# Filter layers 1 and 2 during the first eight tiles of x, one root for them, and weights in column blocks

## The diff under test

- Layers 1 and 2 of the network (steps 0 to 3) run ahead of the first transpose; the squares of tiles 0 to 7 stand between them on ScalarE. One root and one reciprocal serve tiles 0 to 7; tiles 8 to 15 keep one for each pair.
- Steps 4 and 5 (layer 3) follow tile 11 on TensorE and the last tiles on the others; steps 6 and 7 follow the first u projection. The first words of layer 3 are copied by a function of their own.
- The order of the parameter loads changes: zT goes first on the queue of x, all network weights are waited for ahead of step 0, biases and taps follow x. The load of w4 moves from behind tile 1 to behind tile 6 and the skip row from the end to behind tile 3. GpSimd makes the skip row first, then the w4 sums, the load of the u weights and the words.
- In the first quarter ScalarE centres the third projection ahead of evacuating the fourth, and VectorE evacuates all 16 filter chunks behind the convolution of the third.
- w_in, w_hyena_out, w_pool_out and w_out lie in DRAM as blocks of 128 columns, [block, partition, 1024], and the weight tiles in SBUF have the block ahead of the row chunk.

```diff
-    win_d = din("w_in", [D, 8192])
+    win_d = din("w_in", [64, 128, D])
...
-    win_v = win_d.rearrange("(j p) n -> p j n", p=128)
...
+    win_v, who_v, wpo_v, wout_v = (w.rearrange("b p k -> p b k") for w in (win_d, who_d, wpo_d, wout_d))
...
-        wu = AR[:, A_B:A_B + 4096].rearrange("p (w j n) -> p w j n", w=2, j=8)
-        wx = PW[:, 0:4096].rearrange("p (w j n) -> p w j n", w=2, j=8)
+        wu = AR[:, A_B:A_B + 4096].rearrange("p (w b j n) -> p w b j n", w=2, b=2, j=8)
+        wx = PW[:, 0:4096].rearrange("p (w b j n) -> p w b j n", w=2, b=2, j=8)
...
+            e.dma_start(out=zT[0:66, :], in_=zT_d).then_inc(ld_f1, 16)
             for a in range(16):
                 e.dma_start(out=xs(a), in_=x_d[a * 128:(a + 1) * 128, :]).then_inc(ld_x[a], 16)
-                if a == 1:
+                if a == 3:
+                    e.dma_start(out=dsf[0:65, :], in_=hd_d.partition_broadcast(65)[:, 0, :]).then_inc(ld_d, 16)
+                if a == 6:
                     e.dma_start(out=w4, in_=fw4_d).then_inc(ld_w4, 16)
-            e.dma_start(out=dsf[0:65, :], in_=hd_d.partition_broadcast(65)[:, 0, :]).then_inc(ld_d, 16)
+            for o, i in ((bin_sb, bin_d), (cw_sb, cw_d), (cb_sb, cb_d), (negt_sb, negt_d), (pbs_sb, pbs_d)):
+                e.dma_start(out=o[:, :], in_=i).then_inc(ld_par, 16)
...
-                    e.wait_ge(ld_f1, 48)
-                if fs == 2:
-                    e.wait_ge(ld_par, 144)
+                    e.wait_ge(ld_f1, 80)
                 if li > 0:
...
             def transpose_x(a):
                 if a == 0:
-                    e.wait_ge(ld_par, 144)
+                    e.wait_ge(ld_n, 32)
...
-                    group(bank(r), [(wu[:, w, j, cc * 128:(cc + 1) * 128], hTr[:, j, r])
+                    group(bank(r), [(wu[:, w, cc, j, :], hTr[:, j, r])
                                     for j in range(8)]).then_inc(u_mm, 1)
...
-            filt(0)
-            filt(1)
+            for fs in range(4):
+                filt(fs)
             for a in range(16):
                 transpose_x(a)
-                if a == 13:
-                    filt(2)
-                    filt(3)
+                if a == 11:
+                    filt(4)
+                    filt(5)
 
             for q in range(4):
                 if q == 0:
                     u_proj(0, 0, 0)
-                    filt(4)
-                    filt(5)
-                    u_proj(0, 0, 1)
                     filt(6)
                     filt(7)
+                    u_proj(0, 0, 1)
                     u_proj(0, 1, 0)
                     u_proj(0, 1, 1)
...
-                if li == 2:
-
-                    e.wait_ge(f_sin, fs + 1)
-                    e.activation(out=HA[0:64, ts], in_=hC[0:64, ts], func=AF.Copy).then_inc(h_hi, 1)
-                    e.activation(out=HB[64:128, ts], in_=hC[64:128, ts], func=AF.Copy).then_inc(h_hi, 1)
+
+            def first_words(tb):
+                ts = slice(tb * 512, (tb + 1) * 512)
+                e.wait_ge(f_sin, tb + 5)
+                e.activation(out=HA[0:64, ts], in_=hC[0:64, ts], func=AF.Copy).then_inc(h_hi, 1)
+                e.activation(out=HB[64:128, ts], in_=hC[64:128, ts], func=AF.Copy).then_inc(h_hi, 1)
 
...
+            def std(a, b):
+                e.wait_ge(x_sq, b)
+                if a == 0:
                     e.wait_ge(eps_ok, 1)
-                e.activation(out=rs_sb[:, 2 * p:2 * p + 2], in_=ss_sb[:, 2 * p:2 * p + 2], func=AF.Sqrt, bias=epsc[:, 0:1],
+                e.activation(out=rs_sb[:, a:b], in_=ss_sb[:, a:b], func=AF.Sqrt, bias=epsc[:, 0:1],
                              scale=1.0 / D).then_inc(x_std, 1)
 
 
             def norm(a):
-                e.wait_ge(x_rstd, a // 2 + 1)
+                e.wait_ge(x_rstd, max(a // 2 - 2, 1))
                 if a >= 4:
                     e.wait_ge(x_tr, a - 3)
                 e.activation(out=xn(a), in_=xs(a), func=AF.Copy, scale=rs_sb[:, a:a + 1]).then_inc(x_na, 1)
 
-            for o, i in ((fb_sb, fb_d), (fw1_sb[0:66, :], fw1_d), (zT[0:66, :], zT_d)):
+            for o, i in ((ident, ident_d), (gn_sb, gn_d)):
+                e.dma_start(out=o[:, :], in_=i).then_inc(ld_n, 16)
+            for o, i in ((fw1_sb[0:66, :], fw1_d), (fb_sb, fb_d), (fw2_sb, fw2_d), (fw3_sb, fw3_d)):
                 e.dma_start(out=o[:, :], in_=i).then_inc(ld_f1, 16)
-            for o, i in ((ident, ident_d), (gn_sb, gn_d), (fw2_sb, fw2_d), (fw3_sb, fw3_d), (bin_sb, bin_d), (cw_sb, cw_d),
-                         (cb_sb, cb_d), (negt_sb, negt_d), (pbs_sb, pbs_d)):
-                e.dma_start(out=o[:, :], in_=i).then_inc(ld_par, 16)
+            square(0)
+            square(1)
             filt_arg(0)
             filt_arg(1)
-            square(0)
-            square(1)
+            square(2)
+            square(3)
             filt_sin(0)
             filt_sin(1)
-            for p in range(8):
-                std(p)
-                if p + 1 < 8:
-                    square(2 * p + 2)
-                    square(2 * p + 3)
-                norm(2 * p + 1)
+            square(4)
+            square(5)
             filt_arg(2)
             filt_arg(3)
+            square(6)
+            square(7)
             filt_sin(2)
             filt_sin(3)
-            e.wait_ge(ld_par, 144)
+            std(0, 8)
+            norm(1)
+            norm(3)
+            for p in range(4, 8):
+                square(2 * p)
+                square(2 * p + 1)
+                std(2 * p, 2 * p + 2)
+                norm(2 * p - 3)
+            filt_arg(4)
+            filt_arg(5)
+            norm(13)
+            norm(15)
+            filt_sin(4)
+            first_words(0)
+            filt_sin(5)
+            first_words(1)
+            e.wait_ge(ld_par, 80)
...
                     u_evac(0, 0, 0)
-                    filt_arg(4)
-                    filt_arg(5)
+                    e.wait_ge(st_w, 16)
                     u_center(0, 0, 0)
-                    filt_sin(4)
-                    filt_sin(5)
-                    u_evac(0, 0, 1)
                     filt_arg(6)
                     filt_arg(7)
+                    filt_sin(6)
+                    first_words(2)
+                    filt_sin(7)
+                    first_words(3)
+                    u_evac(0, 0, 1)
                     u_center(0, 0, 1)
-                    filt_sin(6)
-                    filt_sin(7)
                     u_evac(0, 1, 0)
                     for ch in range(8):
                         decay(0, ch)
+                    u_center(0, 1, 0)
                     u_evac(0, 1, 1)
-                    u_center(0, 1, 0)
                     for ch in range(8, 16):
                         decay(0, ch)
                     u_center(0, 1, 1)
...
-            def rstd(p):
-                e.wait_ge(x_std, p + 1)
-                e.reciprocal(out=rs_sb[:, 2 * p:2 * p + 2], in_=rs_sb[:, 2 * p:2 * p + 2]).then_inc(x_rstd, 1)
+            def rstd(a, b):
+                e.wait_ge(x_std, max(a // 2 - 2, 1))
+                e.reciprocal(out=rs_sb[:, a:b], in_=rs_sb[:, a:b]).then_inc(x_rstd, 1)
...
-            filt(0)
-            filt(1)
-            e.wait_ge(ld_par, 144)
-            e.tensor_tensor(out=bsc_sb[:, :], in0=pbs_sb[:, 0:8], in1=pbs_sb[:, 8:16], op=ALU.mult).then_inc(p_bs, 1)
+            for fs in range(4):
+                filt(fs)
+            e.wait_ge(ld_n, 32)
+            rstd(0, 8)
             for p in range(8):
-                rstd(p)
+                if p >= 4:
+                    rstd(2 * p, 2 * p + 2)
                 norm(2 * p)
                 if p:
                     gain(2 * p - 2)
                     gain(2 * p - 1)
             gain(14)
             gain(15)
-            filt(2)
-            filt(3)
             filt(4)
             filt(5)
+            e.wait_ge(ld_par, 80)
+            e.tensor_tensor(out=bsc_sb[:, :], in0=pbs_sb[:, 0:8], in1=pbs_sb[:, 8:16], op=ALU.mult).then_inc(p_bs, 1)
...
                     u_conv(0, 0, 1)
-                    for ch in range(8):
-                        filter_evac(0, ch)
                     u_product(0, 0)
                     u_conv(0, 1, 0)
-                    for ch in range(8, 16):
+                    for ch in range(16):
                         filter_evac(0, ch)
                     u_conv(0, 1, 1)
                     u_product(0, 1)
...
-                e.dma_start(out=ws3(i), in_=ws_src[i]).then_inc(ld_ws[i], 16)
+                e.dma_start(out=ws(i).rearrange("p (b k) -> p b k", b=4), in_=ws_src[i]).then_inc(ld_ws[i], 16)
...
-                e.dma_start(out=wu[:, 0], in_=win_v[:, :, 1024 + c0:1280 + c0]).then_inc(ld_wu, 16)
-                e.dma_start(out=wu[:, 1], in_=win_v[:, :, 2048 + c0:2304 + c0]).then_inc(ld_wu, 16)
+                e.dma_start(out=flat(wu[:, 0]), in_=win_v[:, 8 + 2 * q:10 + 2 * q, :]).then_inc(ld_wu, 16)
```

(102 more changed lines are left out.)

38 lines of the change are left out of this document (11 added, 27 removed).

## The computation

```python
def rms_norm(x, g):
    y = x * lax.rsqrt(jnp.mean(x * x, axis=-1, keepdims=True) + NORM_EPS)
    return y * g
def implicit_filters(L, w1, b1, w2, b2, w3, b3, w4, freq):
    z, t = filter_features(L)                       # (2048, 33)
    h = jnp.sin(freq * (z @ w1 + b1))
    h = jnp.sin(freq * (h @ w2 + b2))
    h = jnp.sin(freq * (h @ w3 + b3))               # (2048, 64)
    k = (h @ w4).reshape(L, 2, 1024) * decay[:, None, :]
    return k[:, 0], k[:, 1]
def reference(x, ...):                              # x (8, 2048, 1024)
    h = rms_norm(x, g_norm)
    proj = h @ w_in + b_in                          # 8192 columns
    hy_in, hy_z, pl_in, pl_z, gates = ...           # 3072, 1024, 1024, 1024, 2*1024
    uc = centred_short_conv(hy_in, conv_w, conv_b)  # 3 taps
    x0, x1, v = uc[..., :1024], uc[..., 1024:2048], uc[..., 2048:]
    k_fwd, k_bwd = implicit_filters(...)
    v = bidir_long_conv(v * x1, k_fwd, k_bwd, hyena_d)
    out_h = (v * x0 * silu(hy_z)) @ w_hyena_out
    y_p = multiscale_pool_mixer(pl_in, pool_w, pool_b, pool_scale) * silu(pl_z)
    out_p = y_p @ w_pool_out
    x = x + (sigmoid(gates0) * out_h + sigmoid(gates1) * out_p) @ w_out
    return rms_norm(x, g_final)
```

## Where the time went without the edit

| what | value |
|---|---|
| time, median of 3 runs | 1094.42 us (1093.75 to 1095.19) |
| profiled execution, time | 1093.12 us |
| its span, slowest core (6) | 1091.6 us (cores 1084.2 to 1091.6) |
| busy PE / DVE / ACT / POOL | 88% / 63% / 41% / 11% |
| chain that ended last | PE 71%, DVE 13%, issue 6%, DMA 4%, ACT 4% |
| PE busy, 20 to 34 us | 0.00 of 14 us |
| PE busy, 34 to 62 us | 16.82 of 28 us, mean granted clock 0.70 |
| PE busy, 62 to 126 us | 46.73 of 64 us |
| PE busy, 160 to 400 us | 224.12 of 240 us, mean granted clock 0.99 |
| matmuls that waited for the load of w_pool_out | 2.1 us, once |
| queue of GpSimd's transfers | 36448 packets, 23.60 MB, 17.5% of 16 engines |

### One profiled run, no edit

The page is one execution under the profiler, slowest core; times in us unless marked ns, Lnnn a source line. Parts: engine busy times, 40 slices in busy tenths (PEclk is TensorE's granted clock), DMA queues, the critical chain, the costliest instruction groups (busy, mean ns, idle before and its releaser), DMA issues.

```text
span 1091.6 us, 15731 instructions; the slowest of 8 cores (1084.2 to 1091.6 us)
## 1 busy us (share of the span) xinstructions
PE 965.2 (88%) x5548; PEld 541.6 (50%) x5600; DVE 687.5 (63%) x771; ACT 449.7 (41%) x669; POOL 124.4 (11%) x136
## 2 busy tenths in 40 slices
PE   1497599979989989998998998999889999999997
PEld 0342268634448753445874444876334444444343
DVE  3877738995865998574899577499922222222277
ACT  2975643423663434565342376343412211222143
POOL 4447000010000010000001000000100001333200
PEclk9798889999999998999998999999899999999999
DMA  8922503178211319320126721111696507013097
GB/s 271 221 62 24 73 20 71 42 176 148 62 25 59 74 55 201 116 38 21 60 53 167 147 72 25 47 53 43 175 223 196 77 1 137 18 17 61 21 258 262
DMA packets 57909, 105.65 MB, mean 97 GB/s; under 512 B 3747, under 2 KB 40421, under 8 KB 55528
## 3 DMA queue, kind: packets, MB, share of 16 engines
q1 hardware_dynamic: 19790, 80.41, 23.0%
q0 software_dynamic: 36448, 23.60, 17.5%
q10 hardware_dynamic: 1594, 0.64, 0.3%
HBM read 110.92 MB, written 17.30 MB: 117 GB/s over the span
## 4 chain that ended last, share of the span: by engine, by line
PE 71%; DVE 13%; issue 6%; DMA 4%; ACT 4%; ACTq 1%; DVEq 0%; POOLq 0%
PE ps L465 68%; DMA s_AR<-w_pool_out 2%; DMA s_pbs<-pool_bs 2%; DVE s_AR L1188 1%; DVE s_AR L1263 1%; DVE s_HT L1147 1%; DVE s_AR L1294 1%; DVE s_AR L1254 1%; DVE s_AR L1256 1%; DVE s_AR L1255 1%; ACT s_AR L913 1%; PE ps L650 1%; PE ps L533 1%; DVE s_AR L1285 1%; DVE s_AR L1219 1%
## 5 line engine op out<-in xcount | busy, mean ns | idle before, releaser
L465 PE MATMUL ps<-s_AR 128*128 128x256 bf16 (+1 forms) x2285 | 348.2, 308 | 6.8 <-ACT s_AR L913 3.5
L465 PEld LDWEIGHTS ps<-s_AR 128*128 128x128 bf16 x2304 | 225.1, 98 | 118.5 <-issue 9.0
L465 PE MATMUL ps<-s_HT,s_AR 128*128 128x512 bf16 x1024 | 234.9, 382 | 14.3 <-ACT s_AR L896 8.0
L465 PE MATMUL ps<-s_HT,s_PW 128*128 128x512 bf16 x768 | 191.1, 405 | 25.5 <-ACT s_AR L947 17.8
L465 PEld LDWEIGHTS ps<-s_HT,s_AR 128*128 128x128 bf16 x1024 | 100.3, 98 | 138.7 <-issue 21.0
L465 PEld LDWEIGHTS ps<-s_HT,s_PW 128*128 128x128 bf16 x768 | 77.7, 103 | 127.8 <-issue 52.9
L1188 DVE SCALAR_TENSOR_TENSOR s_AR<-s_AR,s_cw 128x1536 f32<-128x1536 f32 x96 | 123.8, 1330 | 17.6 <-ACT s_AR L907 12.3
L1363 DVE TENSOR_TENSOR s_AR<-ps,s_AR 128x512 bf16<-128x512 f32 x32 | 22.1, 691 | 91.6 <-PE ps L465 91.6
L1370 DVE TENSOR_TENSOR s_AR<-ps,s_AR 128x512 f32<-128x512 f32 x32 | 22.1, 691 | 88.4 <-PE ps L465 88.4
L1178 DVE TENSOR_TENSOR s_AR<-ps,s_AR 128x512 bf16<-128x512 f32 x64 | 41.6, 690 | 37.9 <-PE ps L465 37.2
L465 PE MATMUL ps<-s_PW,s_AR 128*128 128x512 bf16 x246 | 59.0, 379 | 2.5 <-DMA s_AR<-w_pool_out 2.1
(11 more groups left out here) (118 smaller groups left out, 1063.2 us busy)
## 6 DMA issues: line engine op xcount, KB each, us to landing
s_AR<-ftab SPq DMA_DIRECT2D x32, 512.0 KB, 3.8
s_AR<-itab SPq DMA_DIRECT2D x16, 1024.0 KB, 13.2
s_AR<-x SPq DMA_DIRECT2D x16, 512.0 KB, 19.3
s_PW<-w_in POOLq DMA_DIRECT2D x16, 512.0 KB, 10.8
s_PW<-x SPq DMA_DIRECT2D x16, 512.0 KB, 8.0
out<-s_PW SPq DMA_DIRECT2D x16, 512.0 KB, 6.2
s_AR<-w_in POOLq DMA_DIRECT2D x8, 512.0 KB, 25.9
yhs<-s_AR SPq DMA_DIRECT2D x4, 1024.0 KB, 5.6
```

What stands on the lines that cost most here:

```text
L465: last = e.matmul(out, lhsT=l, rhs=r, start=(start and i == 0), stop=(stop and i == len(pairs) - 1))
```

## A guess before measuring

A chain through VectorE and ScalarE was taken to bound the first 127 us, where the change acts, with TensorE following. Terms: +10 - 3 - 2 - 1 = +4 us, about 1098 us, range 1085 to 1106.

## Measured

The kernel now needs 1.4% more time.

The changed kernel takes 1109.41 us (median of 4 runs, 1109.06 to 1109.83) against 1094.09 us for the kernel before (median of 4 runs): ratio 1.0138, 95% interval 1.0125 to 1.0152, slower by 15.3 us. The forecast had the direction; the size lies above its range.

The account below looks back on a forecast made before the run.

Parts of the forecast that it names:

- The first root comes 10 us later, at 42.5 us: Start of the kernel: weights, then layers 1 and 2 ahead of the first root, inverted at 32.45 us before.
- The terms beside the range reductions: Up to the first root: weights landed 17.5 us, matmul and argument 3, sine, two squares, argument 5, sine and root 2.
- The two terms for the range reductions: VectorE ahead of the first root: 7 us for layer 1 and 8 us for layer 2.
- From the first root to the u projection, the normalised tiles give 3 us back: Stretch of 29.6 us before: 3 us less, with half of the squares out of the way and GpSimd quiet.
- The projections up to x0 give 2 us back: From u projection to first x0 projection, 64.7 us before: 2 us less, though layer 3 needs the same operations.
- Column blocks give 1 us: Later weight waits: the only one in the table is 2.1 us, of which 1 us was counted as gain.
- The opposite case: First root keeps its old time, gains of 3, 2 and 1 us remain, projections lose 4 us of stalls: 1084 us.

## Afterwards

### Why the direction was right and the size wrong

**The main cause.** The change put 16 float32 operations of VectorE (range reduction of filter layers 1 and 2, 4.5 us a layer beside an idle GpSimd) ahead of the first root of the mean square, at a time when GpSimd splits the skip row and the last filter weight without a gap. Beside it they took 12.9 + 12.2 = 25.1 us. With GpSimd's work moved behind layer 2 and nothing else changed but the issue of one weight load that goes with it, they took 4.5 + 4.7 us, the first root came at 35.0 us instead of 52.1 us, and the kernel took 1098.0 us instead of 1109.4 us. So 11.4 of the 15.3 us of loss go with that overlap, after some 5 us that GpSimd costs the normalisations in its new place. It was not the transfers of x: without GpSimd both layers were fast with the DMA engines full (share 0.99 and 1.02), and beside it layer 1 was slow at a share of 1.00 and layer 2 at 0.44. Bringing the weights of layer 1 in early, so that this layer ran before GpSimd began, gave nearly as much (1097.5 us). The two gains don't add up: both together gave 1094.7 us, 14.7 us less than the changed kernel.

**The rest of the loss.** The weights in column blocks cost 2 to 3 us in the changed kernel: without them it took 1106.1 us instead of 1109.4 us, with intervals that overlap, and the mean of its eight cores was 1.8 us shorter. On the kernel before they cost 6 us alone (1100.1 against 1094.2 us). GpSimd's queue then moved the same bytes in a third of the packets, and the load of the stored pooling results landed in 24.7 us instead of 17.2 us, so that the matmuls waited for it (3.1 us on the slowest core with blocks alone, 3.5 us in the changed kernel); without blocks it landed in 17.6 us and that wait was gone. Another 1.9 us of those 6 us arise before the first x0 projection (mean of eight cores). 1.0 us of them lies between the root and the u projection, where GpSimd began the skip row 2.1 us earlier and the last two normalisations of VectorE took 4.4 us instead of 2.5 us beside it; that this is the cause was read off the traces and not tested. The rest of them has no account. The kernel that took 1094.7 us had the blocks; the same without them was not run.

**The steps of the prediction, one by one.**

- *The first root comes 10 us later, at 42.5 us.* This step failed: it came 19.7 us later, at 52.14 us. The terms beside the range reductions were right in sum: 17.5 + 3 + 5 + 2 = 27.5 us were forecast and 52.14 - 25.1 = 27.0 us measured, with the last weight landing at 17.56 us. The two terms for the range reductions, 7 + 8 = 15 us, measured 25.1 us. They make 10 of the 12 us by which the whole sum was short (+4 us forecast, +15.9 us measured between the profiled spans). I had the measured 10.4 us of layer 1 beside a busy GpSimd and the 0.43 us of one operation beside an idle one in front of me, and took for both layers something between. But the change also moved GpSimd's work: w4 and the skip row are now loaded so late that GpSimd starts at 17 us and ends at 48.6 us, which covers both layers but for the last operation. Drawn on one time line, the two would have given 10.4 us or more for each: the same sum would then have come to about 1104 us.
- *From the first root to the u projection, the normalised tiles give 3 us back.* Measured 1.0 us on the slowest core and 2.9 us in the mean of eight: right in kind, since GpSimd was idle there (a normalisation took 0.74 us).
- *The projections up to x0 give 2 us back.* Measured 4.1 us on the slowest core, 5.9 us in the mean. Here the early layers do help; putting layer 2 back behind the transposes lengthened this stretch by 1.7 us and the one before it by 2.1 us, and shortened the time to the root by 11.1 us, for 1103.8 us.
- *Column blocks give 1 us.* Wrong in sign. I looked at which wait would go (2.1 us for w_pool_out) and not at what shares the DMA engines with a faster transfer: the wait for w_pool_out went, and one for the pooling results came in its place (3.5 us).
- *The opposite case, the weights land by 13 us and both layers fit under the arrival of the first eight tiles, 1084 us.* The condition is real, and not enough: with the weights of layer 1 first in their queue, layer 1 ran before GpSimd began (4.5 us), but layer 2 ran under it (13.8 us) and the time was 1097.5 us. Only with GpSimd behind layer 2 as well did the root come at 29.6 us; the kernel then took 1094.7 us, the same as before within 0.2% (ratio 0.9987 to 1.0023), not 1084. Against the kernel before, the root came 2.9 us earlier and the stretch from the u projection to the first x0 projection was 5.2 us shorter, which is near what that case forecast. It was paid back by the normalisations beside GpSimd (35.8 us from root to u projection, against 29.6) and behind the first x0 projection (965.5 us in the mean of eight cores, against 960.0).

**With the Trainium skill.** VectorE's operations here do not grow in proportion: the same TENSOR_SCALAR of 128x512 takes anything from 0.43 us to 2.57 us, and 2.57 us is about 0.43 us plus one GpSimd operation of 2.12 us. The Trainium skill, page "SBUF — State Buffer", section "SBUF: two separate sides", says why: VectorE, in its modes with two ports or with two SBUF inputs (these only against a GpSimd operation that reads SBUF), and GpSimd take one port pair in turns, each for a whole instruction, while transfers cannot slow an engine. The traces agree on both points, in their times: 12.22 us of VectorE in layer 1 beside GpSimd against 3.85 us without, at the same DMA share. Ports they do not show. The page "DMA: Bandwidth & Descriptors" of the Trainium skill, section "Queues, rings and completion order", says that each DMA engine goes round its queues and drains a whole packet of one before it turns to the next. That agrees with the landing of the pooling results at 24.7 instead of 17.2 us once the weights' packets were fewer and larger; that turns of packets are the mechanism is argued, not shown.

**Open.** Where GpSimd's work was moved, the stretch behind the first x0 projection was about 2 us longer than in the changed kernel (965.3 and 965.5 us against 963.5 us in the mean of eight cores). The waits for the pooling results in it range from none to 7.3 us between cores, and have a mean of 2.6 and 2.7 us against 2.1 us in the changed kernel and 0.8 us (for w_pool_out) before. The clock is another part: in the 30 us behind that mark the granted clock was 0.96 in the mean of eight cores before, 0.94 in the changed kernel and 0.92 in the two runs with GpSimd's work moved. On the kernel before, the first stretch of work behind the mark took 26.8 us on a core that was granted 1.00 and 29.4 us on one that was granted 0.89. The rest of the 2 us, and why the clocks and waits differ, was not tried.

### What to carry to other kernels

Before work is moved ahead on one engine, lay the timeline of the engine that slows it beside the new place: free time on VectorE is worth little while GpSimd is busy, and a change that moves both engines' work needs both time lines. If one stretch of GpSimd work must run somewhere, look for VectorE operations that it does not slow (here those that read PSUM kept their length) or for a stretch without any, and check what it slows in its new place: here the normalisations, by 5 us. Larger pieces made one transfer faster here at the cost of another that ran beside it: look at which of them is needed first.

### What the runs showed of the hardware

- A VectorE operation beside a busy GpSimd was longer by up to one GpSimd operation: 0.43 -> 2.57 us (128x512 float32 TENSOR_SCALAR), 0.69 -> 2.71 us (TENSOR_TENSOR of the same shape), 0.74 -> 2.88 us (128x1024, float32 to bf16). GpSimd's own operations grew far less beside them: most TENSOR_TENSOR kept 2.12 us, and the two w4 sums took 2.54 and 2.52 us beside range reductions and 2.34 us each beside an idle VectorE (kernel before).
- The gain, a VectorE TENSOR_TENSOR that reads PSUM and one small SBUF tile, was not slowed: 2.34 us for two beside a busy GpSimd (at 37.99 us, with its work moved behind layer 2), 2.35 us beside an idle one (at 57.47 us in the changed kernel).
- With the same bytes in about a third of the packets, one queue's transfers of 1 MB landed in 27.6 instead of 37.7 us (median of two), and a transfer of 3 MB on another queue in 24.7 instead of 17.2 us (20.7 to 26.0 instead of 15.0 to 18.3 us over the eight cores).
